# Block 0's front: window means as band products on TensorE, modulation strips laid beside them

## The diff under test

The two first stages, the cleared padding, the gains' stage and the old pooling stage give way to two new ones. Tokens, pooling weights and a host-made band matrix (128 x 3 x 4 x 143, the window weights minus the identity) are read in the setup stage, ahead of all strips. The window stage squares the tokens on ScalarE, scales the bands by each token's 1/rms on VectorE, and forms the pooled, transposed tokens as products of a token tile (as weights) with its scaled band, added up in PSUM over the tiles; the modulation's scale is applied on the way out, and its shift enters only at the ends of the streams. The pool stage multiplies by pool_w in float32, applies the gain on VectorE afterwards, and squares the new tokens for the next norm, which gets its 1/rms ready. Strips become plain calls (one row bank instead of two, no loops): six of block 0 in the window stage (parts 1, 0, 2), six in the pool stage (4, 3, 5), four of block 1 beside the routed norm, eight in the choice stage as before. The router's logits are formed with the tokens as weights, straight in the layout that the choice reads.

```diff
-PAD = 8
-OFF_LAT = PAD
-OFF_CTX = OFF_LAT + N_LAT + 2 * PAD
-PADDED = OFF_CTX + N_CTX + PAD
+REACH = max(WINDOWS) // 2
+BAND = P + 2 * REACH - 1
...
+                sp.dma_start(band[:], io["band"]).then_inc(core.band_landed, 16)
+                for n in range((T_LAT + T_CTX) // 2):
+                    src, at = (io["x"][0], 2 * n) if 2 * n < T_LAT else (io["ctx"][0], 2 * n - T_LAT)
+                    sp.dma_start(x[:, 2 * n:2 * n + 2, :], src.rearrange("(t p) d -> p t d", p=P)[:, at:at + 2, :])\
+                      .then_inc(core.x_in_landed[n], 16)
+                sp.dma_start(w_pool[:], io["pool_w"][0].rearrange("g (k p) d -> p (g k) d", p=P)).then_inc(core.w_pool_landed, 16)
...
+class Strips:
+    def __init__(self, core, block, parts):
+        self.core, self.block, self.parts = core, block, parts
+        self.numbers = [2 * part + i for part in parts for i in range(2)]
         self.first = core.chunks
+        core.chunks += 2 * len(self.numbers)
     def allocate(self, stack):
+        core, nc = self.core, self.core.nc
+        name = f"mod{self.block}_{self.parts[0]}"
+        self.row_bank = stack.enter_context(nc.psum_tensor(f"{name}_rows", [P, BANK], F32))
+        self.col_bank = stack.enter_context(nc.psum_tensor(f"{name}_cols", [P, BANK], F32))
+        self.row = stack.enter_context(nc.sbuf_tensor(f"{name}_row", [P, BANK], F32))
+        self.cleared, self.copied, self.turned, self.ready = (
+            core.sem(f"{name}_{n}") for n in ("cleared", "copied", "turned", "ready"))
         return self
+    def load(self, sp, j):
         w = self.core.io["mod_w"][self.block].rearrange("(h k p) (u m) -> p h k u m", p=P, h=2, m=BANK)
+        n = self.numbers[j]
+        for h in range(2):
+            load_chunk(self.core, sp, self.first + 2 * j + h, w[:, h, :, n:n + 1, :],
+                       lambda place: place[:].rearrange("p (k u m) -> p k u m", k=KC // 2, u=1))
     def clear(self, dve):
+        self.core.nc.vector.memset(self.row_bank[:], 0.0).then_inc(self.cleared, 1)
+    def product(self, pe, j):
         core, nc = self.core, self.core.nc
+        if j == 0:
+            pe.wait_ge(self.cleared, 1)
+        wait(pe, self.copied, j)
+        for h in range(2):
+            at = self.first + 2 * j + h
+            landed(core, pe, at)
+            for q in range(GROUPS):
+                rows = slice(GROUP_ROWS * q, GROUP_ROWS * q + 2)
+                last = nc.tensor.matmul(self.row_bank[rows, :], core.silu_c[:, GROUPS * h + q, :],
+                                        core.raw[at % RING][:, BANK * q:BANK * (q + 1)], start=h == 0, stop=h == 1)
+            last.then_inc(core.chunk_done, 1)
+    def copy_out(self, act, j):
+        chunk_done(self.core, act, self.first + 2 * j + 1)
+        wait(act, self.turned, j)
+        self.core.nc.scalar.activation(self.row[:], self.row_bank[:], ACT.Copy).then_inc(self.copied, 1)
+    def turn(self, pe, j, finished=0):
+        pe.wait_ge(self.copied, j + 1)
+        if finished:
+            self.wait_ready(pe, finished)
+        for c in range(BANK // P):
+            at = 8 * self.numbers[j] + 2 * c
+            last = self.core.nc.tensor.matmul(self.col_bank[:, at:at + 2], self.row[:, c * P:(c + 1) * P], self.core.pick[:],
+                                              start=True, stop=True)
+        last.then_inc(self.turned, 1)
+    def finish(self, dve, n):
+        core, nc, part = self.core, self.core.nc, self.parts[n]
+        dve.wait_ge(self.turned, 2 * n + 2)
+        cols = core.mod[self.block][:, 16 * part:16 * part + 16]
+        bias = core.mod_bias[:, 48 * self.block + 8 * part:48 * self.block + 8 * part + 8]
+        done = sum(1 + (p in (1, 4)) for p in self.parts[:n])
+        nc.vector.tensor_tensor(cols.rearrange("p (c s) -> p c s", s=2),
+                                self.col_bank[:, 16 * part:16 * part + 16].rearrange("p (c s) -> p c s", s=2),
+                                bias.unsqueeze(2).to_broadcast([P, KC, 2]), ALU.add).then_inc(self.ready, 1)
+        if part in (1, 4):
+            dve.wait_ge(self.ready, done + 1)
+            nc.vector.tensor_scalar(cols, cols, 1.0, None, ALU.add).then_inc(self.ready, 1)
+    def wait_ready(self, eng, n):
+        eng.wait_ge(self.ready, sum(1 + (p in (1, 4)) for p in self.parts[:n]))
...
-def modulation_stage(core, block, x, load, rstd):
...
+        if beside:
+            beside.allocate(st)
+        strip_of = {2 * j + 1: j for j in range(len(beside.numbers))} if beside else {}
...
+                    if e * 2 + i in strip_of:
+                        j = strip_of[e * 2 + i]
+                        beside.copy_out(act, j)
+                        if j + 2 < len(beside.numbers):
+                            beside.load(act, j + 2)
+                        else:
+                            ahead.load(act, j + 2 - len(beside.numbers))
                 copy_lo(*LAST)
-                if router:
-                    act.wait_ge(routed, tiles)
-                    nc.scalar.activation(by_expert[:], by_expert_sum[0:EXPERTS, 0:tiles * P], ACT.Copy).then_inc(by_expert_ready, 1)
             @blk.vector
...
-                        last = nc.tensor.matmul(by_expert_sum[0:EXPERTS, ds((e * 2 + i) * P, P)], w_router[:, k, :],
-                                                ht[i][:, k, :], start=k == 0, stop=k == KC - 1)
+                        last = nc.tensor.matmul(logits[:, (e * 2 + i) * EXPERTS:(e * 2 + i + 1) * EXPERTS], ht[i][:, k, :],
+                                                w_router[:, k, :], start=k == 0, stop=k == KC - 1)
                     last.then_inc(routed, 1)
...
+                    t = e * 2 + i
+                    if t - 1 in strip_of:
+                        beside.turn(pe, strip_of[t - 1])
+                    if t in strip_of:
+                        beside.product(pe, strip_of[t])
                 if router:
                     route(*LAST)
-                    pe.wait_ge(by_expert_ready, 1)
-                    for t in range(tiles):
-                        nc.tensor.transpose(logits[:, t * EXPERTS:(t + 1) * EXPERTS], by_expert[:, t * P:(t + 1) * P],
-                                            core.ident[0:EXPERTS, 0:EXPERTS])
+                if tiles - 1 in strip_of:
+                    beside.turn(pe, strip_of[tiles - 1])
 
...
-                    beside.products(pe)
+                    for j in range(len(beside.numbers)):
+                        beside.product(pe, j)
+                        beside.turn(pe, j)
...
-                    beside.load(sp, early=False)
+                    for j in range(2, len(beside.numbers)):
+                        beside.load(sp, j)
...
+def band_pieces():
+    pieces = []
+    for n, base in ((T_LAT, 0), (T_CTX, N_LAT)):
+        for t in range(n):
+            lo, hi = max(0, t * P - REACH + 1), min(n * P, t * P + P + REACH)
+            kind = 0 if t == 0 else 2 if t == n - 1 else 1
+            for a in range(0, n * P, BANK):
+                first, end = max(lo, a), min(hi, a + BANK)
+                if first < end:
+                    pieces.append((t + base // P, kind, base + first, first - (t * P - REACH + 1), end - first))
+    return pieces
+def window_stage(core, x, rstd, band, pooled, mod, ahead):
+    nc = core.nc
+    pieces = band_pieces()
+    lat, ctx = slice(0, N_LAT), slice(N_LAT, TOK)
+    with ExitStack() as st:
+        def sb(n, shape, dt=F32):
+            return st.enter_context(nc.sbuf_tensor(f"win_{n}", shape, dt))
+        decay = Decay(core, st)
+        mod.allocate(st)
+        eps, zeros = sb("eps", [P, 1]), sb("zeros", [P, P], F32R)
+        scaled = [sb(f"scaled{t}", [P, len(WINDOWS), BAND]) for t in range(tiles)]
+        shift, weight_sum, squares = sb("shift", [P, KC, 2, 2 * REACH]), sb("weight_sum", [P, 64]), sb("squares", [P, D])
+        sums = [st.enter_context(nc.psum_tensor(f"win_sums{i}", [P, 3 * BANK], F32)) for i in range(2)]
+        (eps_set, squared, root, rstd_ready, band_scaled, zeros_made, summed, lat_done, ctx_done, ends_step,
+         weights_summed) = (core.sem(f"win_{n}") for n in (
+             "eps_set", "squared", "root", "rstd_ready", "band_scaled", "zeros_made", "summed", "lat_done", "ctx_done",
+             "ends_step", "weights_summed"))
+        def scale(k, s):
+            return core.mod_col(0, 1, s)[:, k:k + 1]
+        with core.block() as blk:
+            @blk.sync
+            def _(sp):
+                for j in range(len(mod.numbers)):
+                    mod.load(sp, j)
+                for j in range(2):
+                    ahead.load(sp, j)
+            @blk.tensor
+            def _(pe):
+                def window_sums(k):
+                    if k == 0:
+                        pe.wait_ge(zeros_made, 1)
+                    wait(pe, lat_done, k - 1)
+                    wait(pe, ctx_done, k - 1)
+                    for b, n in enumerate((BANK, BANK, N_CTX)):
```

(243 more changed lines are left out.)

209 lines of the change are left out of this document (12 added, 197 removed).

## What the kernel has to compute

```python
silu_c, silu_cc = jax.nn.silu(c), jax.nn.silu(c_ctx)
for i in range(DEPTH):                       # block 0: pooling; block 1: RG-LRU
    mod_l = (silu_c @ mod_w[i] + mod_b[i])   # mod_w[i]: 1024 x 6144, float32
    mod_c = (silu_cc @ mod_w[i] + mod_b[i])
    sh1, sc1, g1, sh2, sc2, g2 = split(mod)  # one set for each stream
    h = modulate(x, sh1, sc1)                # rms_norm(x) * (1 + scale) + shift
    # block 0, for each group g of 256 channels with window w in (2, 4, 8, 16):
    #   lo, hi = clip(t - w // 2, 0, n), clip(t + w - w // 2, 0, n)
    #   pooled = mean(h[lo:hi]) - h[t];  o = (pooled @ pool_w[g]) * pool_scale
    x = x + g1 * o
    x = x + g2 * expert_choice_ffn(modulate(x, sh2, sc2), router, w_gate, w_up, w_down)
```

## The kernel as it stood

| | |
|---|---|
| median of 3 runs | 2393.76 us (2392.62 to 2395.36) |
| the profiled execution's own time | 2394.39 us |
| its span, granted TensorE clock | 2392.8 us, 0.921 |
| PE busy | 2056.1 us (86%) |
| DVE busy | 1758.7 us (73%) |
| ACT busy | 1249.9 us (52%) |
| DMA, mean | 557.85 MB, 233 GB/s |

### One profiled run, no edit

The page is one execution under the profiler, slowest core; times in us unless marked ns, Lnnn a source line. Parts: engine busy times, 40 slices in busy tenths (PEclk is TensorE's granted clock), DMA queues, the critical chain, the costliest instruction groups (busy, mean ns, idle before and its releaser), DMA issues. The chain is left out here.

```text
span 2392.8 us, 31583 instructions
## 1 busy us (share of the span) xinstructions
PE 2056.1 (86%) x11240; PEld 1684.2 (70%) x11240; DVE 1758.7 (73%) x2092; ACT 1249.9 (52%) x1278; POOL 312.0 (13%) x139
## 2 busy tenths in 40 slices
PE   6666779999999999999838899929819999999993
PEld 2334459988899998888726777718517888888882
DVE  1585868887788888877554786762578999999993
ACT  1302345555555555555365667640317777777772
POOL 0010002222223222222100111100000110111010
PEclk9978769999999999999958999969859999999996
DMA  9442697888778888878350212030249999999994
GB/s 349 162 159 92 265 322 255 270 259 263 256 243 267 269 272 266 265 252 266 95 158 14 62 31 97 36 123 27 97 174 378 388 394 404 391 391 400 398 356 158
DMA packets 253183, 557.85 MB, mean 233 GB/s; under 512 B 12271, under 2 KB 165063, under 8 KB 228551
## 3 DMA queue, kind: packets, MB, share of 16 engines
q1 hardware_dynamic: 239783, 509.92, 58.9%
q0 software_dynamic: 13344, 47.19, 7.2%
HBM read 510.93 MB, written 46.14 MB: 233 GB/s over the span
## 5 line engine op out<-in xcount | busy, mean ns | idle before, releaser
L945 PE MATMUL moe_gu<-moe_x,moe_w_hi 128*128 128x320 f32 x2048 | 527.2, 343 | 0.9 <-DVE moe_x L1043 0.9
L1036 DVE TENSOR_TENSOR moe_w_lo<-raw,moe_w_hi 128x2048 fp32r<-128x2048 f32 x192 | 437.7, 2287 | 67.0 <-ACT moe_w_hi L990 67.0
L945 PE MATMUL moe_gu<-moe_x,moe_w_lo 128*128 128x160 f32 x2048 | 452.5, 241 | 0.0
L945 PEld LDWEIGHTS moe_gu<-moe_x,moe_w_lo 128*128 128x128 f32 x2048 | 380.2, 191 | 0.6
L945 PEld LDWEIGHTS moe_gu<-moe_x,moe_w_hi 128*128 128x128 f32 x2048 | 368.6, 189 | 2.5 <-DVE moe_x L1043 1.1
L990 ACT ACTIVATE moe_w_hi<-raw 128x2048 fp32r<-128x2048 f32 x192 | 364.7, 1909 | 3.8 <-PEq L107 3.8
L1332 DVE TENSOR_TENSOR moe_w_lo<-raw,moe_w_hi 128x2048 fp32r<-128x2048 f32 x128 | 289.5, 2286 | 18.5 <-ACT moe_w_hi L1292 18.2
L1292 ACT ACTIVATE moe_w_hi<-raw 128x2048 fp32r<-128x2048 f32 x128 | 245.3, 1918 | 94.4 <-PEq L107 40.0
L963 PE MATMUL moe_y_sum<-moe_w_hi,moe_h 128*128 128x512 f32 x512 | 201.5, 394 | 0.0
L907 POOL DMA_INDIRECT x_lat<-moe_y,index_t x16 | 89.2, 5574 | 665.1 <-DVE moe_y_ctx L1077 665.1
L1332 DVE TENSOR_TENSOR moe_w_lo<-row_raw,moe_w_hi 128x2048 fp32r<-128x2048 f32 x64 | 146.4, 2289 | 27.3 <-ACT moe_w_hi L1292 27.3
(11 more groups left out here) (277 smaller groups left out, 4124.2 us busy)
## 6 DMA issues: line engine op xcount, KB each, us to landing
raw<-in_moe_w_up SPq DMA_DIRECT2D x126, 1024.0 KB, 6.8
raw<-in_moe_w_gate SPq DMA_DIRECT2D x98, 1024.0 KB, 7.0
raw<-in_moe_w_down SPq DMA_DIRECT2D x96, 1024.0 KB, 6.6
raw<-in_mod_w SPq DMA_DIRECT2D x48, 1024.0 KB, 10.4
row_raw<-in_moe_w_down SPq DMA_DIRECT2D x32, 1024.0 KB, 7.2
row_raw<-in_moe_w_gate SPq DMA_DIRECT2D x30, 1024.0 KB, 7.7
raw<-in_lru_w_in SPq DMA_DIRECT2D x8, 1024.0 KB, 9.2
x<-in_x POOLq DMA_DIRECT2D x8, 512.0 KB, 6.6
```

Of the source, the lines that this page charges most:

```text
L945: last = nc.tensor.matmul(out[:, 0:cols * slots], w[at][:, col:col + P], x[:, k, 0:cols, :], start=k == 0 and n == 0, stop=k == KC - 1 and ...
L1036: nc.vector.tensor_tensor(w_lo[s % PLACES][:], core.raw[(first + s) % RING][:], w_hi[s % PLACES][:].bitcast(F32), ALU.subtract).then_inc(c ...
```

## Measured

The kernel now needs 1.6% less time.

The changed kernel took 2355.65 us (median of 4 runs, 2352.93 to 2360.45), against 2393.35 us (4 runs) before: 0.9843 of it, 95% interval 0.9825 to 0.9862, or 37.7 us less. The profiled execution took 2354.11 us, its span is 2352.5 us, its granted clock 0.916.

What follows compares the result with a forecast made beforehand. Block 0's front was taken as serial stages, with TensorE becoming the limit: 41 us gained by the pool stage's end, routed norm about even, choice up to 4 lost, net 38; 2356 us predicted, 2340 to 2374.

Steps and rivals of the forecast that it cites:

- The main cause of the gain: Front of block 0: 31.5 us stage removed, 12 MB less strips before pooling, TensorE the limit; 41 us gained.
- The means leaving VectorE: Old pooling stage, VectorE busy 70.9 of 81.1 us: the change takes the means off it; no separate gain given.
- The window stage: Front of block 0: 26 us start, 40 band products, 28 six strips, some 8 stalls and shifts; end near 102.
- The pool stage: After the windows: tiles 36 us, six strips 19, spread rows 4, clock and tail 6; 65 us, end near 167.
- The choice: Stage after block 0's routed norm: keeps eight strips, with one row bank; up to 4 us lost.
- The routed norm: Block 0, 44.1 us before: four strips add 12 us on TensorE, squares and logits' turning back go; about even.
- Block 1: Behind block 0's front: expert stages unchanged, so the end follows the sum of the front's stages; no loss priced.
- The way to slower: TensorE stays at slow level through windows, pool and norm: 190 us grow by some 60, 2415 us; slower 0.04.

## Looking back

### Why the prediction held in its total and missed in its steps

The forecast was 2356 us, 38 less than before; 2355.65 us was measured. That the total came out to the microsecond was luck: two errors of about 25 us stood against each other. The front won 65 us where 41 were forecast, by ending serial stages and hiding transfers, and 25 us were lost behind it, most of them to the router's new form, which had been priced at nothing. (A strip is 512 columns of mod_w, read in two chunks.)

**The main cause of the gain: right.** It said that TensorE becomes the limit of the front, and that the strips' transfers, once hidden, shorten it. The front up to the pooled tokens fell from 208.3 to 142.9 us. With all twelve strips of block 0 multiplied first and nothing beside the pooling, the same point came at 165.8 us and the kernel took 2385.55 instead of 2355.65 us. So 23 of the 65 us are the overlap of transfers with band and pooling products. The other 42 are for the most part the end of serial stages: 112.6 us of token norm, gain rows and pooling behind the transfers became 30.0 of band products and 43.7 of pooling, with the four strips of block 1 that stood in the pooling moved to the routed norm. That this part is shared out so is read from the traces; it was not taken apart further.

**The means leaving VectorE: overrated.** The prediction counted it among the gains, because VectorE was busy in 70.9 of the 81.1 us of the old pooling stage. With the means left out of the old kernel altogether it was 11.0 us faster, no more: TensorE first took four strips as they landed, until 163 us, and then needed 36.5 us for the pooling products. The stage itself ended 7.0 us earlier. As TensorE products the means take 30 us, so by this estimate the move alone would have lost; that it pays because the same products also transpose the tokens, which did away with the token norm's stage of 31.5 us, and because strips can stand between them, is an argument from these numbers and was not run by itself.

**The window stage: mis-sized by 22 us.** It was to end near 102 us and ended at 80.3. Band products of 136 to 143 columns were priced at 0.35 us; they took 0.25 (2.98 us for twelve), so the eight pieces of 128 channels took 31 us instead of 40. A strip with its serial copy took 3.6 us instead of 4.6, since two chunks that have both landed go through in 1.90 us, not twice 1.04. Its products began 1.3 us earlier, and its stalls and shifts took some 3 us instead of 8. The pool stage, put at 65 us, took 62.4. The choice, said to lose up to 4 us, took 47.2 us instead of 49.4.

**The routed norm: the step that failed.** It was called "about even"; it took 64.8 us instead of 50.3 (the forecast had read the old one as 44.1, without its last 6 us). The four strips were foreseen. What was not: the router's new form, priced at nothing because it drops the turning back of the logits. At the upper level both forms cost the same, 1.9 us a tile. But with token tiles as weights and 16 moving columns the granted clock was 0.50 to 0.54 through block 1's norm and 0.68 on average in block 0's, and at the lower level a tile's products took 3.43 us and its transposes 1.95 instead of 1.09. From the norm's first tile to the choice's first round, block 0 took 54.1 us before and 69.4 after; with the strips moved elsewhere 59.6 us, and with the old router as well 44.0 us. So what else changed there (the squares left the norm) won 10 us, the strips took 10 back, so that these two are about even as foreseen, and the router's form cost the other 15 to 16. With the strips moved elsewhere, kernels with the two forms of router took 2360.54 and 2331.65 us: 28.9 us, 15.4 of them in block 0 and 12.3 in block 1. The old kernel with this one part of the change took 2417.44 us, 23.0 more than without it.

**Block 1: not seen at all.** The prediction said that what lies behind block 0 is unchanged. The norm helper is shared, so the new router also came into block 1, and 10.8 us of the lead were lost between its norm and its experts. With the old router in block 1 alone the kernel took 2342.03 us.

**The way to slower.** TensorE at its slow level through windows, pool and norm was given as the rival, with 2415 us. The granted clock was 0.99 and 0.94 in the first two stages and 0.68 in the norm: of these three stages the level fell for long only in the one with the router's products. The price it rested on, 1.89 us for a chunk, was read in a stretch whose granted clock is recorded as 1.00. It is the price of the lower level all the same, for it stands again in the old kernel's choice, at a granted 0.50:

```profile
289.25 1.89 PE L292 MATMUL mod_rows<-raw,silu_c 128*2 128x512 f32 x8 [2.81 <-DMA raw<-in_mod_w]
...
289.30:291.10 1.80, 1.80 (x9) 0.09 (x9) 1.73 (x4) 0.00 (x0) 0.00 (x0) 0.50 1.06 398
```

So the granted clock of 1.00 recorded for the old kernel's first stage does not agree with the times of its chunks.

**Full rows at the lower level.** The Trainium skill, "TensorE: Matmul & The Clock Gate", section "Why this matters for your kernels", advises keeping TensorE continuously busy, without idle gaps, to hold the upper level. In the changed kernel's second routed norm TensorE's rows show 16.00 of 16.00 us busy, in matmuls and in weight loads, at a granted 0.50. Taken alone, that advice would have had this stretch rise; the measurement decides, and a stretch that looks full in the busy column can stand at the lower level.

What stays open: the old router beside the four strips of block 0's norm was not tried, as its sums and the strips together need more of PSUM than is left; and why block 0's routed norm took 75.9 us to the choice's first round when all strips went first, against 69.4 and 72.8 us in two kernels with the same code up to there.

### What to carry to other kernels

Read the granted clock beside the busy time: a product turned round to save an extra step can cost the same at the upper level and still keep TensorE at the lower one, with all its neighbours; try it alone before it is bundled. Before moving work off a busy engine, see which engine's order ends the stage: here an engine busy for 87% of a stage of 81.1 us held 7.0 us of it. And where a helper is shared, look for its other callers before calling the rest of the kernel unchanged.

### What the runs showed of the hardware that was not expected

TensorE with no gap in its rows stayed at 0.50 granted clock for 28 us (1674 to 1702 us) while each tile's transposes and 16-column products alternated; with 128-column products and 16-column weights in their place, gaps included (14.64 of 16 us busy), it had risen to 1.00 some 10 us into the same norm. In block 0's norm of the changed kernel, where strips stand between such products, the level not only failed to rise but fell while the rows of TensorE were full:

```profile
170.00:174.00 4.00, 3.82 (x35) 3.82 (x35) 2.56 (x4) 0.62 (x2) 0.00 (x0) 1.00 0.96 274
174.00:176.00 2.00, 2.00 (x14) 2.00 (x13) 0.68 (x1) 0.00 (x0) 0.00 (x0) 0.64 1.00 395
176.00:180.00 4.00, 4.00 (x20) 0.84 (x19) 2.51 (x2) 0.00 (x0) 0.00 (x0) 0.50 1.04 418
```

Why this form of product keeps the level low is not shown by these runs, only that it does.

Float32 products of 136 to 143 columns with a new weight tile each cost 0.25 us, no more than 2-column ones (1.05 us for four, 0.26 each).
